# Sixteen modulation units moved from VectorE multiply-adds to TensorE products with the weight tiles stationary

### What is the reference?

```python
def ada_terms(cvec, w_mod, b_mod):
    m = jax.nn.silu(cvec) @ w_mod + b_mod
    m = m.reshape(m.shape[:-1] + (N_MOD, D_MODEL))
    return [m[..., i, None, :] for i in range(N_MOD)]
...
lower = jnp.einsum("bhnid,bhnjd->bhnij", k_beta, k) * decay_strict
t_inv = lax.linalg.triangular_solve(lower + eye, eye, left_side=True, lower=True, unit_diagonal=True)
...
x = x + g1 * lat_out
x = x + g2 * conv_ffn(modulate(x, norm2_g[l], sh2, sc2), ...)
```

### Which lines change?

At fill n PE itself multiplies unit 8 + n: for each of its two halves, eight products with a 128x128 weight tile stationary and one column of silu(c) moving, summed in bank C. VectorE no longer touches the weights there; its bias additions stay where they were. The fills of the two later feed-forward stages stay on VectorE.

```diff
+            def modulate(u):
+
+                w = unit(("mod", 0, u)).rearrange("p (k n) -> p k n", k=KT)
+                bank = C.take(pe, ("ada", 0, u))
+                for j in range(2):
+                    for k in range(KT):
+                        ins = mm(bank[:, j:j + 1], w[:, k, j * P:(j + 1) * P], cs[:, k, 0:1], start=k == 0, stop=k == KT - 1)
+                        if j == 0 and k == 0:
+                            pay(ins)
+                owe()
+                C.done(("ada", 0, u), ins)
...
             for what, *args in DELTA:
                 dict(prepare=prepare, level=level, advance=advance,
-                     fill=lambda n: n and fill_sum(C, 0, 7 + n))[what](*args)
+                     fill=lambda n: n < 16 and modulate(8 + n))[what](*args)
...
-                dve.wait_ge(cs_ready, 2 if part else 1)
+                dve.wait_ge(cs_ready, 2)
...
-                    c = cs[:, i, 0:1] if part == 0 else cs2[:, i:i + 1]
+                    c = cs2[:, i:i + 1]
...
-                filled.append((C if part == 0 else A, ("ada", part, u)))
+                filled.append((A, ("ada", part, u)))
...
             def fill_place(n):
-                if n < 16:
-                    fill(0, 8 + n)
                 if n >= 1:
                     ada(0, 7 + n)
```

### What did one profiled run look like?

The page is one execution under the profiler, slowest core; times in us unless marked ns, Lnnn a source line. Parts: engine busy times, 40 slices in busy tenths (PEclk is TensorE's granted clock), DMA queues, the critical chain, the costliest instruction groups (busy, mean ns, idle before and its releaser), DMA issues.

```text
span 2509.5 us, 34753 instructions
## 1 busy us (share of the span) xinstructions
PE 2219.3 (88%) x12568; PEld 1911.4 (76%) x12569; DVE 1392.1 (55%) x2440; ACT 908.6 (36%) x1465; POOL 83.8 (3%) x104
## 2 busy tenths in 40 slices
PE   7899587958999899799999977989898989889897
PEld 4646486957888786688888666979797878878796
DVE  1432576863555513333340336868686868777687
ACT  3213402011111212100011215757575756666574
POOL 0000133310000000000000000000000000000000
PEclk9999687978999999899999986999898989999999
DMA  9211011236777542267773022979696969798893
GB/s 318 86 64 51 0 34 35 69 100 205 254 246 241 180 137 92 73 218 249 239 249 118 1 92 90 369 230 364 226 363 228 362 229 347 243 316 275 281 307 138
DMA packets 395704, 484.43 MB, mean 193 GB/s; under 512 B 14461, under 2 KB 366158, under 8 KB 395214
## 3 DMA queue, kind: packets, MB, share of 16 engines
q1 hardware_dynamic: 391840, 478.52, 57.0%
q10 hardware_dynamic: 3630, 2.90, 0.4%
HBM read 480.33 MB, written 1.05 MB: 192 GB/s over the span
## 4 chain that ended last, share of the span: by engine, by line
PE 80%; DVE 10%; issue 5%; ACT 3%; POOL 1%; DMA 0%; DVEq 0%; SPq 0%; ACTq 0%
PE bank L577 14%; PE bank L895 12%; PE bank L1068 10%; PE bank L1070 10%; PE bank L1069 10%; PE bank L916 6%; PE bank L961 2%; PE bank L1093 2%; PE bank L811 2%; DVE facc L1674 2%; PE bank L567 1%; PE bank L816 1%; PE bank L1175 1%; PE bank L623 1%; PE bank L533 1%
## 5 line engine op out<-in xcount | busy, mean ns | idle before, releaser
L2084 DVE TENSOR_TENSOR ring_parts<-ring,ring_parts 128x1024 fp32r<-128x1024 f32 x480 | 568.6, 1222 | 80.6 <-ACT ring_parts L1573 78.5
L1573 ACT ACTIVATE ring_parts<-ring 128x1024 fp32r<-128x1024 f32 x480 | 483.4, 1051 | 95.0 <-PE bank L1070 94.5
L1068 PE MATMUL bank<-ring_parts,xg_parts 128*128 128x256 f32 x1408 | 399.7, 284 | 0.0
L1069 PE MATMUL bank<-ring_parts,xg_parts 128*128 128x256 f32 x1408 | 398.7, 283 | 0.0
L1070 PE MATMUL bank<-ring_parts,xg_parts 128*128 128x256 f32 x1408 | 398.6, 283 | 0.0
L577 PE MATMUL bank<-arena,ring 128*128 128x256 f32 (+1 forms) x1360 | 348.7, 416 | 42.9 <-DVE arena L1952 31.4
L577 PEld LDWEIGHTS bank<-arena,ring 128*128 128x128 f32 x1360 | 264.4, 197 | 117.9 <-issue 50.2
L895 PE MATMUL bank<-arena,ring 128*128 128x256 f32 x1408 | 317.3, 384 | 6.8 <-ACT arena L1273 6.8
L895 PEld LDWEIGHTS bank<-arena,ring 128*128 128x128 f32 x1408 | 268.9, 192 | 44.0 <-issue 7.6
L1068 PEld LDWEIGHTS bank<-ring_parts,xg_parts 128*128 128x128 f32 x1408 | 270.4, 192 | 2.5
L1069 PEld LDWEIGHTS bank<-ring_parts,xg_parts 128*128 128x128 f32 x1408 | 270.3, 192 | 2.5
(11 more groups left out here) (307 smaller groups left out, 2640.1 us busy)
## 6 DMA issues: line engine op xcount, KB each, us to landing
ring<-in_moe_w_up_dram SPq DMA_DIRECT2D x168, 512.0 KB, 6.4
ring<-in_moe_w_gate_dram SPq DMA_DIRECT2D x160, 512.0 KB, 6.1
ring<-in_moe_w_down_dram SPq DMA_DIRECT2D x152, 512.0 KB, 6.0
ring<-in_ada_w_dram SPq DMA_DIRECT2D x48, 1024.0 KB, 5.2
ring<-in_w_in_dram SPq DMA_DIRECT2D x39, 1024.0 KB, 5.2
ring<-in_w_mod_dram SPq DMA_DIRECT2D x24, 1024.0 KB, 5.3
ring<-in_w_up_dram SPq DMA_DIRECT2D x22, 1024.0 KB, 5.1
ring<-in_w_out_dram SPq DMA_DIRECT2D x12, 1024.0 KB, 5.1
```

Source lines behind the costliest of these rows:

```text
L1068: first = mm(bank, lh, rh, start=start, stop=False, skip_group_check=True)
L1069: mm(bank, lh, rl, start=False, stop=False, skip_group_check=True)
L1573: F(half_of(wH[n % 3], i), raw[i % HALVES], ACT.Copy).then_inc(wh_ready, 1)
L2084: V.tensor_tensor(half_of(wL[n % 3], i), raw[i % HALVES], half_of(wH[n % 3], i), ALU.subtract).then_inc(split_ready, 1)
```

### What were the times without the change?

| | before |
|---|---|
| median of 3 runs | 2507.93 us (2507.3 to 2508.45) |
| span of the profiled execution | 2509.5 us |
| busy PE / PEld / DVE / ACT | 88% / 76% / 55% / 36% |
| L1674 DVE (all multiply-adds of fills), page | x384, 157.6 us, mean 479 ns |
| L816 / L800 / L811 PE, stretch 345 to 575 us | x328 43.3 us / x320 42.4 us / x259 35.7 us |
| L1674 DVE, same stretch | x90, 37.2 us |
| L548 PE, same stretch | x64, 9.5 us |
| stretch 350 to 400 us | PE 43.99, DVE 46.29 us busy, granted clock 1.00 |
| stretch 500 to 550 us | PE 34.38, DVE 33.68 us busy, granted clock 0.76 |

### What happened to the run time?

Slower: a run takes 3.3% more time than it did.

| | before | after |
|---|---|---|
| median | 2507.93 us | 2590.9 us (2583.42 to 2591.58) |
| ratio to before | | 1.0326, 95% interval 1.0309 to 1.0342 |
| span of the profiled execution | 2509.5 us | 2589.8 us |

The kernel became 3.3% slower, 83 us. From the page of the kernel after: first busy times, then the granted clock in 40 slices, and the groups of the new products (line 560).

A forecast was written before the change was run, and what follows sets the result against it. The prediction took the delta rule's stage as a ping-pong between PE and VectorE, with little PE slack in a level. About +14 us in the levels, less about 6 saved in the last state steps, gave +8: 2516 us, range 2508 to 2521.

The forecast's parts named there:

- In a level VectorE's fill is worth at most PE's idle time of 1.04 us: Delta-rule level: removing roughly 3.5 us of VectorE work gains at most the 1.04 us PE idles in 5.15 us.
- Bank C delays each unit by 1.15 us, since VectorE frees it only behind the level's last subtraction: Within a level: the bias addition holds bank C, so PE could start near 371.6 us, 1.15 us late.
- Sixteen pairs take 1.8 us: A unit's products on PE within a level: sixteen pairs at 0.11 us each, 1.35 us more than before.
- Half clock comes behind idle time, and more work on PE lifts the clock: Last two state steps: half clock after idle times of 7.15 and 4.64 us; shorter idle times save time by the clock.
- About 6 us come back at the end of the second half, mostly by the clock: Last two state steps: three products of 1.8 us and bank waits replace VectorE's fills, saving about 6 us.
- seven or eight levels at 1.35, 0.5, and twice 2.3: Added time: seven or eight levels about 10 us; level one, bank C free, 0.5; two before state steps, about 2.3 each.

### Why the prediction had the direction right and the size wrong

The change moved sixteen weight units from VectorE to PE, where each is 16 products of one moving column, summed in one PSUM bank (C). Ten of the units stand between the levels of the delta rule, the steps of its two halves in which PE and VectorE take turns; the others stand behind the last level of each half and between the last state steps. A pair is a weight load and its product as the trace records them. The change made the kernel 83 us slower, and it was forecast 8 us slower. The main cause is the work that it puts on PE, in two parts of similar size: 28 more load-and-product pairs a unit (38 us), and the fall of PE's clock that the one-column products bring (49 us). The parts are read from two kernels between before and after (before is the time measured beside these two kernels; the clock in the levels was 1.00 in both):

| kernel | us | step |
|---|---|---|
| before | 2508.2 | |
| VectorE relieved, PE with two of the sixteen products (4 pairs) a unit, one column, the rest of the sum left out | 2504.0 | -4.2 |
| all sixteen products (32 pairs), broadcast to 128 columns | 2542.1 | +38.1 |
| the change: the same with one column | 2590.9 | +48.8 |

Point by point:

- *In a level VectorE's fill is worth at most PE's idle time of 1.04 us.* Right. With VectorE relieved and only two products a unit a level took 12.35 us against 12.28: the wait for bank C took the place of the old idle time. With all products on 128 columns and no wait it took 14.29 us, of which the 28 added pairs are 3.1; the remaining 11.2 are 1.1 less than before.
- *Bank C delays each unit by 1.15 us, since VectorE frees it only behind the level's last subtraction.* Right in the levels, 1.10 us in the trace. Its worth in all was underrated: with 128 columns, moving the bias addition one fill earlier saved 23 us, of which 17.3 us is idle time of PE (18.3 to 1.0 us), 3.7 us of it at the end of each half.
- *Sixteen pairs take 1.8 us.* This step failed first, and it was a misreading of the rows: the four pairs with which the kernel before sums a unit's partitions (line 548) are two products of the program, since each float32 product stands in the trace as two pairs. A unit's 16 products are 32 pairs, 3.65 us at full clock. With it the sum gives a level of 1.10 + 128 pairs x 0.112 = 15.4 us; 15.47 were measured with 128 columns. The 28 pairs more in each of 16 units are 50 us of PE work, and 38 showed in the time, most of the difference because the 128-column work also kept the clock up at the end of the second half (last point). (The Trainium skill, "FP8 and Floating Point Precision", section "TensorE Precision Notes", states that true FP32 takes four passes through the array. The trace shows two pairs for a product; whether each makes two passes, it does not show.)
- *Half clock comes behind idle time, and more work on PE lifts the clock.* This step failed too, since the work was of one column, and it is the larger loss. The forecast read the falls of before as the result of idle times of 7.15 and 4.64 us. In the kernel after, three one-column units ran with idle times of 0.40 us between them, PE busy 22.70 of 24 us, at a granted clock of 0.53, and 5.93, 6.90 and 6.90 us long. With the moving column broadcast to 128 columns, same loads, same waits but for 0.1 us, these three took 3.65 us each, the clock was 1.00 in the levels and the kernel 49 us faster. The products behind a unit pay as well: the first products of the next level (line 812) took 6.44 us instead of 3.65. From 328 to 628 us the mean granted clock was 0.88 before, 0.79 with the change and 0.94 with 128 columns. Idle time is not ruled out as a cause beside it: with 128 columns one unit behind a wait of 3.84 us took 5.03 us.
- *About 6 us come back at the end of the second half, mostly by the clock.* Wrong in sign. From the end of VectorE's work of the last level to its first reciprocal behind the state steps passed 44.9 us before (512.99 to 557.88) and 61.9 after (578.39 to 640.34). With two products a unit it was 40.5 (513.87 to 554.36): the 4.4 us that VectorE's absence gives back are there, and the other 28 one-column pairs of each of five units cost 21.4. With 128 columns it was 46.6 (548.80 to 595.35), only 6.1 more than with two products for 15.6 us of added PE work: the products of a state step (line 841) took 1.87 us there and 3.53 with two products. So more work on PE did lift the clock, where the work had 128 columns.

The forecast's terms also add up to about 15 us and not 14 (seven or eight levels at 1.35, 0.5, and twice 2.3), which changes little. The kernel with 128 columns, where all 32 pairs a unit run and the clock in the levels is 1.00, is 34 us slower than before; the step from there to 83 us is the clock.

The Trainium skill, "TensorE: Matmul & The Clock Gate", Part 1, says that a hardware monitor sets the ratio of the clock by how busy the array has been recently, and names two states of 1.2 and 2.4 GHz. The trace agrees with the two states (0.216 and 0.112 us a pair); the profile's busy time of PE does not tell which of them is granted, as it was 95% of 578 to 602 us at a granted clock of 0.53.

The wait and the one column work together. Against the change (2590.9 us), broadcasting alone gave 49 us, the early bias addition alone 41 (34 to 47 by its single executions) and both 72, less than the sum of 90. Of the early addition's 41 us some 17 are PE's idle time itself; most of the rest is put down to the clock, since without the wait four of ten one-column units in the levels passed without a fall, where with it none did. With PE busy in all of 65 us the mean clock was still 0.87, so the wait is not needed for the fall. What stays after both repairs is 11 us above before (ratio 1.0045, 1.0028 to 1.0061): in a level the 28 pairs cost 3.1 us, the removed idle time gives back 1.1, and 2.0 remain.

Whether it is the number of moving columns, of output columns or of written PSUM values that keeps the clock up stays open: broadcasting changed the three at once.

### What carries over to other kernels?

Before work moves from VectorE to PE, find which of them has idle time in that very stage, and count PE's work in the records of the trace and not in the products of the program: here 16 float32 products were 32 pairs. A matrix-vector product with the weights stationary pays a full weight load for a single moving column, the same as for 128 columns, and a run of such products can drop PE's clock for itself and for the dense work behind it; a moving operand broadcast to 128 columns costs no more time at full clock, and here saved 49 us. When a unit's result passes through a single PSUM bank, place its reader where the bank is free before the next unit asks for it.

### What did the runs show of the hardware?

- A pair with one moving column took 0.112 us at full clock and 0.216 us at half clock, and a pair with 128 broadcast columns 0.112 us (32 in 3.65 us): the columns cost nothing there. Behind the same wait of 3.85 us, with 0.51 and not 0.40 us between them, three units of 128 columns took 3.65 us each at the same place as the three of one column named next.
- One-column pairs back to back did not bring PE back to the upper clock: three units, 5.93, 6.90 and 6.90 us long, at a granted clock of 0.53 in 578 to 602 us, with PE shown busy in 22.70 of 24 us.
- Such pairs can lower the clock with no idle time ahead: in the kernel after, the first unit took 3.65 us at full clock with no wait, and line 812 right behind it 5.28 us instead of 3.65.
- Two products (4 pairs) of one column a level left the clock at 1.00 in the levels (345 to 395 us), with a wait of 1.10 us ahead of each.
- In a stretch of 65 us in which PE was shown busy throughout, one-column units among products of 128 columns went with a mean granted clock of 0.87; with the units broadcast to 128 columns it was 1.00 in 55 us.
